# Latent attention: query and key expansion in 128-row products, one rotation for all heads, scores as three float32r products

### What does this kernel compute?

```python
# S = 512 tokens, 8 heads, NOPE = 64, ROPE = 32, V = 64, Q_LORA = 384, KV_LORA = 256
q  = (rms_norm(c_q, q_norm_g) @ w_uq).reshape(B, S, 8, 64 + 32)
q_nope, q_rope = q[..., :64], apply_rope(q[..., 64:], cos, sin)
kv = (rms_norm(c_kv, kv_norm_g) @ w_ukv).reshape(B, S, 8, 64 + 64)
k_nope, v = kv[..., :64], kv[..., 64:]
k_rope = apply_rope(k_r, cos, sin)                  # one for all heads
s = (q_nope . k_nope + q_rope . k_rope) * (64 + 32) ** -0.5
o = softmax(s) @ v
```

### What does the change do?

The query columns of a chunk (four heads of 96) are put in a new order when the weights are split: first the 64 plain columns of the four heads, then their 32 rotated ones. So each chunk gives three tiles of 128 rows: two with two heads' plain rows each, one with four heads' rows to be rotated. The rotated tiles of both chunks go to one pair of banks (`ur`) and are rotated together. The key's rotated columns are put three times beside one another, so that its tile of 128 rows holds four copies. Queries and keys are split into high and low parts, and the scores of two heads become twelve float32r products: three on row halves and three on row quarters for each head. The copy by GpSimd is gone, and the split of one more weight chunk is done in quarters within the attention.

```diff
         for c in range(2):
-            pl.unit(("uq", L, 2 * c), "a")
-            pl.unit(("uq", L, 2 * c + 1), "a")
-            for u in (2 * c, 2 * c + 1):
-                pl.rope["uq", L, u] = len(pl.rope) + 1
-            pl.add_chunk(("uq", L, c), QT, 2 * 2 * QK_MLA, ("uq", L, 2 * c + 1))
+            if c == 1:
+                pl.aside(("ur", L))
+            pl.unit(("uq", L, c), "ad")
+            pl.add_chunk(("uq", L, c), QT, 4 * QK_MLA, ("uq", L, c))
...
+        def query_put(t, c):
+            of = slot(t, c, QT, 4 * QK_MLA)
+            return (of[:, :, 0:4 * NOPE].rearrange("p k (h w) -> p k h w", h=4),
+                    of[:, :, 4 * NOPE:].rearrange("p k (h w) -> p k h w", h=4))
...
             if it["kind"] == "mla":
-                for b in range(2):
-                    got.append((b, 0, S, QM[0:QK_MLA, 2 * j + b, tok], KM[0:QK_MLA, 2 * j + b, :]))
+                for i, (q, k) in enumerate(((QNH, KNH), (QNH, KNL), (QNL, KNH))):
+                    for b in range(2):
+                        got.append((b, 0, S, q[rows_of(b), j, tok], k[rows_of(b), j, :], i == 0))
+                for q, k in ((QRH, KRH), (QRH, KRL), (QRL, KRH)):
+                    for b in range(2):
+                        rows = slice((2 * j + b) % 4 * ROPE, (2 * j + b) % 4 * ROPE + ROPE)
+                        got.append((b, 0, S, q[rows, j // 2, tok], k[rows, :], False))
...
-                pool.wait_ge(krope_ready, L + 1)
-                pool.wait_ge(acc_ready, pl.acc["ga", L, 1])
-                nc.gpsimd.tensor_copy(KM[NOPE:QK_MLA, :, :], KRO[NOPE:QK_MLA].broadcast_to([ROPE, HEADS, S])
-                                      ).then_inc(krope_copied, 1)
...
-                for u in range(4):
+                for u in range(2):
                     key = ("uq", L, u)
-                    c = pl.chunk["uq", L, u // 2]
+                    c = pl.chunk[key]
+                    weights(c)
+                    last = queries_expanded(c, pair(("ur", L))[:, u, :], 4 * NOPE)
+                    if u == 1:
+                        last.then_inc(acc_ready, 1)
                     take_pair(key)
-                    weights(c)
                     for m in range(2):
...
+                        last = queries_expanded(c, pair(key)[:, m, :], m * P)
                     last.then_inc(acc_ready, 1)
...
-                pe.wait_ge(rope_done, pl.rope["uq", L, 3])
-                pe.wait_ge(act_out, pl.act_out["uk", L, 1])
-                pe.wait_ge(krope_copied, L + 1)
+                pe.wait_ge(dve_out, pl.dve_out["uk", L, 1])
+                pe.wait_ge(krope_lo, L + 1)
+                pe.wait_ge(qrope_lo, L + 1)
                 attention(("mla", L), values_under)
...
-                    if 1 <= n - n0 < 5:
-                        hi_part(pl.chunk[filler_of[name]] + 2, n - n0 - 1)
+                    c, i = pl.chunk[filler_of[name]] + (1 if mla else 2), n - n0 - 1
+                    if 0 <= i < (8 if mla else 4):
+                        hi_part(c + i // 4, i % 4)
...
-                for u in range(4):
+                for u in range(2):
                     key = ("uq", L, u)
                     ready(key)
-                    took(key, nc.scalar.activation(QM[0:QK_MLA, 2 * u:2 * u + 2, :], pair(key)[0:QK_MLA], ACT.Copy,
-                                                   scale=MLA_SCALE))
-                    if u % 2:
-                        hi_of_chunk(pl.chunk["uq", L, u // 2] + 2)
+                    took(key, nc.scalar.activation(QNH[:, 2 * u:2 * u + 2, :], pair(key), ACT.Copy, scale=MLA_SCALE))
+                    if u == 0:
+                        hi_of_chunk(pl.chunk[key] + 2)
                 for u in range(2):
                     key = ("uk", L, u)
                     ready(key)
-                    for b in range(2):
-
-                        ins = nc.scalar.activation(KM[0:NOPE, 4 * u + b:4 * u + 4:2, :],
-                                                   pair(key)[b * NOPE:(b + 1) * NOPE], ACT.Copy)
-                    took(key, ins)
+                    took(key, nc.scalar.activation(KNH[:, 2 * u:2 * u + 2, :], pair(key), ACT.Copy))
+                    if u == 0:
+                        act.wait_ge(rope_done, pl.rope["ur", L])
+                        nc.scalar.activation(QRH[:, :, :], TMP[:, :, :], ACT.Copy, scale=MLA_SCALE
+                                             ).then_inc(qrope_hi, 1)
...
-                dve.wait_ge(krope_ready, L + 1)
-                for u in range(4):
-                    dve.wait_ge(act_out, pl.act_out["uq", L, u])
-                    if u % 2:
-                        lo_of_chunk(pl.chunk["uq", L, u // 2] + 2)
-                    rotate(QM[rows, 2 * u:2 * u + 2, :], rows, 2, mask_mla, rope_done, pl.rope["uq", L, u])
+                dve.wait_ge(krope_hi, L + 1)
+                tt(KRL[:, :], KRO[:, 0, :], KRH[:, :].bitcast(F32), ALU.subtract).then_inc(krope_lo, 1)
+
+                def low_queries(u):
+                    key = ("uq", L, u)
+                    dve.wait_ge(act_out, pl.act_out[key])
+                    nc.vector.scalar_tensor_tensor(
+                        out=QNL[:, 2 * u:2 * u + 2, :], in0=pair(key), scalar=MLA_SCALE,
+                        in1=QNH[:, 2 * u:2 * u + 2, :].bitcast(F32), op0=ALU.mult, op1=ALU.subtract
+                        ).then_inc(dve_out, 1)
+
+                low_queries(0)
+                lo_of_chunk(pl.chunk["uq", L, 0] + 2)
+                key = ("ur", L)
+                ready(key)
+                shuffled = mark(nc.vector.stream_shuffle(SQ[:, :, :], pair(key), mask_mla))
+                tt(TMP[:, :, :], pair(key), TAB[:, 2:3, :].broadcast_to([P, 2, S]), ALU.mult).then_inc(dve_out, 1)
+                dve.wait_ge(dve_step, shuffled)
+                link(tt(SQ[:, :, :], SQ[:, :, :], TAB[:, 3:4, :].broadcast_to([P, 2, S]), ALU.mult))
+                dve.wait_ge(dve_out, pl.dve_out[key])
+                tt(TMP[:, :, :], TMP[:, :, :], SQ[:, :, :], ALU.add).then_inc(rope_done, 1)
+                low_queries(1)
+                dve.wait_ge(qrope_hi, L + 1)
+                nc.vector.scalar_tensor_tensor(out=QRL[:, :, :], in0=TMP[:, :, :], scalar=MLA_SCALE,
+                                               in1=QRH[:, :, :].bitcast(F32), op0=ALU.mult, op1=ALU.subtract
+                                               ).then_inc(qrope_lo, 1)
+                for u in range(2):
+                    key = ("uk", L, u)
+                    dve.wait_ge(act_out, pl.act_out[key])
+                    tt(KNL[:, 2 * u:2 * u + 2, :], pair(key), KNH[:, 2 * u:2 * u + 2, :].bitcast(F32), ALU.subtract
+                       ).then_inc(dve_out, 1)
                 attention(("mla", L))
```

More of the change, by code:

```diff
@@ L131, in value, with aside @@
         self.val[key] = self.nval
-    def weigh(self, key):
+    def aside(self, key):
         self.event(key)
@@ L237, in make_plan @@
         for j in range(3):
-            pl.weigh(("wb", L, j))
+            pl.aside(("wb", L, j))
             pl.gemm(("in", L, j), "d")
-        pl.weigh(("wb", L, 3))
+        pl.aside(("wb", L, 3))
         for j in range(2):
@@ L251, in make_plan @@
         for c in range(2):
-            pl.unit(("uq", L, 2 * c), "a")
-            pl.unit(("uq", L, 2 * c + 1), "a")
-            for u in (2 * c, 2 * c + 1):
-                pl.rope["uq", L, u] = len(pl.rope) + 1
-            pl.add_chunk(("uq", L, c), QT, 2 * 2 * QK_MLA, ("uq", L, 2 * c + 1))
+            if c == 1:
+                pl.aside(("ur", L))
+            pl.unit(("uq", L, c), "ad")
+            pl.add_chunk(("uq", L, c), QT, 4 * QK_MLA, ("uq", L, c))
+        pl.rope["ur", L] = len(pl.rope) + 1
         for c in range(2):
-            pl.unit(("uk", L, c), "a")
+            pl.unit(("uk", L, c), "ad")
         pl.add_chunk(("ukv", L), KT_KV, 4 * CW, ("uv", L, 1))
@@ L289, in make_plan @@
         if j < 4:
-            pl.weigh(("catb", j))
+            pl.aside(("catb", j))
     pl.split(("catb",), KD)
@@ L427, in build_program @@
         C5 = place("C5", [P, 5, S], offset=prob_at)
-        QM = place("QM", [P, HEADS, S], offset=u_at)
-        KM = place("KM", [P, HEADS, S], offset=u_at + KD * S * 4)
+        QNH, QNL, KNH, KNL = (place(name, [P, HEADS // 2, S], F32R, offset=u_at + i * HEADS // 2 * S * 4)
+                              for i, name in enumerate(("QNH", "QNL", "KNH", "KNL")))
+        KRH, KRL = (place(name, [P, S], F32R, offset=arena_at + 4 * (8192 + i * S))
+                    for i, name in enumerate(("KRH", "KRL")))
+        QRH, QRL = (place(name, [P, 2, S], F32R, offset=arena_at + 4 * (15360 + 2 * i * S))
+                    for i, name in enumerate(("QRH", "QRL")))
         VM = view(6144, NT, S)
@@ L502, in build_program @@
         const_ok = sem("const_ok")
-        krope_copied = sem("krope_copied")
+        krope_hi = sem("krope_hi")
+        krope_lo = sem("krope_lo")
+        qrope_hi = sem("qrope_hi")
+        qrope_lo = sem("qrope_lo")
         w_hi = sem("w_hi")
```

(83 more changed lines are left out.)

### What does the profiler show before the change?

The page is one execution under the profiler, slowest core; times in us unless marked ns, Lnnn a source line. Parts: engine busy times, 40 slices in busy tenths (PEclk is TensorE's granted clock), DMA queues, the critical chain, the costliest instruction groups (busy, mean ns, idle before and its releaser), DMA issues.

```text
span 2265.9 us, 27761 instructions
## 1 busy us (share of the span) xinstructions
PE 2156.3 (95%) x11447; PEld 1757.2 (78%) x11447; DVE 1186.2 (52%) x1599; ACT 782.0 (35%) x1221; POOL 47.2 (2%) x77
## 2 busy tenths in 40 slices
PE   6999999899999998998999998999999998999997
PEld 4888887578888886676888886788688876888886
DVE  4655557655555558546334334776743446343334
ACT  3251434542251525533222223453733233222222
POOL 0101000000101000001000000000000000000000
PEclk9999999899999999998999999999999998999998
DMA  4313222012313222014322232134122222223321
GB/s 158 112 57 93 75 75 74 25 35 85 120 38 112 74 68 75 30 38 130 102 93 93 94 107 77 61 108 131 37 75 93 93 93 75 93 93 94 108 95 37
DMA packets 157278, 188.46 MB, mean 83 GB/s; under 512 B 4018, under 2 KB 147700, under 8 KB 157044
## 3 DMA queue, kind: packets, MB, share of 16 engines
q1 hardware_dynamic: 152256, 174.34, 24.3%
q0 software_dynamic: 4464, 12.47, 1.8%
q10 hardware_dynamic: 452, 0.15, 0.0%
HBM read 181.68 MB, written 7.36 MB: 83 GB/s over the span
## 4 chain that ended last, share of the span: by engine, by line
PE 88%; DVE 7%; ACT 3%; issue 1%; DMA 0%; SPq 0%; DVEq 0%; ACTq 0%
PE PS L845 25%; PE PS L847 25%; PE PS L846 25%; PE PS L929 4%; PE PS L941 3%; PE PS L970 3%; DVE TMP L1912 1%; DVE WL L1660 1%; PE PS L909 1%; DVE UL L1712 1%; PE PS L1048 1%; DVE X L1920 1%; ACT PR L1314 1%; DMA ARENA<-in_x 0%; ACT PR L1311 0%
## 5 line engine op out<-in xcount | busy, mean ns | idle before, releaser
L845 PE MATMUL PS<-UH,WH 128*128 128x512 f32 (+1 forms) x1712 | 680.9, 398 | 23.7 <-DVE UL L1712 15.3
L847 PE MATMUL PS<-UH,WL 128*128 128x512 f32 (+1 forms) x1712 | 672.1, 393 | 0.0
L846 PE MATMUL PS<-UL,WH 128*128 128x512 f32 (+1 forms) x1712 | 671.9, 392 | 0.0
L1242 ACT ACTIVATE WH<-WS 128x2048 fp32r<-128x2048 f32 (+1 forms) x111 | 209.6, 1888 | 644.4 <-PE PS L847 644.4
L845 PEld LDWEIGHTS PS<-UH,WH 128*128 128x128 f32 (+1 forms) x1712 | 324.4, 189 | 103.8 <-issue 25.7
L1660 DVE TENSOR_TENSOR WL<-WS,WH 128x2048 fp32r<-128x2048 f32 (+1 forms) x111 | 254.8, 2295 | 244.9 <-ACT WH L1242 244.7
L846 PEld LDWEIGHTS PS<-UL,WH 128*128 128x128 f32 (+1 forms) x1712 | 324.6, 190 | 69.1 <-issue 2.4
L847 PEld LDWEIGHTS PS<-UH,WL 128*128 128x128 f32 (+1 forms) x1712 | 323.8, 189 | 68.8
L1933 DVE TENSOR_TENSOR WL<-WS,WH 128x2048 fp32r<-128x2048 f32 x44 | 100.7, 2289 | 157.8 <-ACT WH L1396 157.8
L1396 ACT ACTIVATE WH<-WS 128x2048 fp32r<-128x2048 f32 x44 | 84.3, 1916 | 264.5 <-PE PS L847 264.5
L845 PE MATMUL PS<-HH,WH 128*128 128x512 f32 x352 | 137.1, 389 | 0.0
(11 more groups left out here) (252 smaller groups left out, 2728.9 us busy)
## 6 DMA issues: line engine op xcount, KB each, us to landing
WS<-in_ffn_w SPq DMA_DIRECT2D x66, 1024.0 KB, 5.2
WS<-in_w_in SPq DMA_DIRECT2D x64, 1024.0 KB, 5.3
WS<-in_w_out SPq DMA_DIRECT2D x8, 1024.0 KB, 5.0
WS<-in_w_gate SPq DMA_DIRECT2D x8, 1024.0 KB, 5.5
WS<-in_w_attn_out SPq DMA_DIRECT2D x4, 1024.0 KB, 5.1
WS<-in_w_lru_out SPq DMA_DIRECT2D x4, 1024.0 KB, 5.1
WS<-in_w_o SPq DMA_DIRECT2D x4, 1024.0 KB, 5.1
bias_skewed<-bias_rows POOLq DMA_DIRECT2D x1, 3072.0 KB, 13.5
```

The costliest lines, as they stand in the source:

```text
L845: nc.tensor.matmul(dst, sh, mh, start=start, stop=False, skip_group_check=True)
L846: nc.tensor.matmul(dst, sh, ml, start=False, stop=False, skip_group_check=True)
L847: return nc.tensor.matmul(dst, sl, mh, start=False, stop=stop, skip_group_check=True)
L1242: nc.scalar.activation(WH[:, c % 2, 0:kt * n], WS[:, c % 2, 0:kt * n], ACT.Copy).then_inc(w_hi, 1)
```

### What were the times without the change?

| what | value |
|---|---|
| time, median of 3 runs | 2267.39 us (2267.22 to 2267.95) |
| the profiled execution's own time | 2267.72 us |
| its span in the profile | 2265.9 us |
| TensorE products, busy | 2156.3 us (95%), 11447 instructions |
| VectorE, busy | 1186.2 us (52%), 1599 instructions |
| ScalarE, busy | 782.0 us (35%), 1221 instructions |
| chain that ended last, by engine | PE 88%, DVE 7%, ACT 3%, issue 1% |

### Faster or slower?

Run time stayed within half a per cent, down by 0.37%.

| | before | after |
|---|---|---|
| time, median | 2267.39 us (2266.65 to 2268.51, 5 runs) | 2258.83 us (2257.63 to 2261.45, 5 runs) |
| ratio after / before | | 0.9963, 95% interval 0.9951 to 0.9976 |
| the profiled execution's own time | 2267.72 us | 2261.45 us |
| its span | 2265.9 us | 2259.7 us |

The kernel became 8.6 us faster, where 33 us were forecast.

The account below looks back on a forecast made before the run. TensorE was taken to bound the attention, VectorE its start. Per layer, 11.5 us around the start plus 8 us of scores less 3 us gave 16.5 us, 33 us for both: 2234 us, between 2220 and 2254 us.

Parts of the forecast that it names:

- Nine fewer products: Ahead of the first score: nine fewer products at 0.23 us save another 2 us in each layer.
- The way from the first query chunk to the first score: Ahead of the attention: rotating all heads at once leaves about 16 us on VectorE and ScalarE, saving 7.5 us.
- The clock: First two attention items, 6.79 us where ordinary ones take 3.82 us: a shorter pause gives back about 2 us.
- The scores: In each attention item: six pairs at 0.23 us, 1.4 us, saving 0.5 us; 8 us a layer.
- Group ends and the moved split: In the attention: one more weight split, and group ends where VectorE may lag, take off 3 us.
- The strongest way to a slower kernel: In the scores: float32r halves and quarters do not overlap, 2.76 us an item, 2271 us; slower 0.06.

### Why was the prediction wrong?

The measured gain, 8.6 us, comes in the main from the one rotation for all heads: the first score starts about 5 us earlier in each layer, 18.1 to 18.3 us instead of 23.2 us after the last product of the first query chunk, and nine fewer products before it give 2 us more. This is read from the chains of waits of both kernels; no run put the four rotations back. Of these 7 us, 3.3 us are paid back in each layer: 1.6 us since TensorE runs at its lower clock for longer, 1.7 us inside the attention. The forecast missed because it counted gains in these last two places, and the main cause is the tile shapes of the scores, row halves and then row quarters between full products: the changes of shape take 0.4 us of each item, and with two shapes in the scores the clock came back only about 10 us behind the first score. With all twelve products on row halves, one shape, the kernel took 2248.45 us, 10.4 us less. Of the 12.6 us a layer by which the forecast was too high, 6.7 us lie in the attention, 3.6 us in the clock and 2.5 us in the way to the first score.

**Nine fewer products, 2 us a layer: right.** Nine at 0.23 us are 2.1 us, and the trace shows 2.2 us. That alone would show little, as the stretch of 400 us that holds them differs by up to 1.8 us between kernels that run the same code there.

**The way from the first query chunk to the first score, forecast at about 16 us: 18.1 and 18.3 us.** The mechanism was right: one rotation of four operations in place of the three that stood on this path. That it is the rotation and not the moved weight split was shown by putting the split back: the first score came no later, 18.1 us behind the first query chunk in the first layer, and the kernel took 2256.1 us against 2258.8 us. In the kernel before, this split stood on the path too, with 2.23 us; behind a single rotation VectorE has room for it. The path was wrong: the forecast counted VectorE and ScalarE alone, and left out that the second key unit on TensorE waits for the low part of the second queries, which VectorE makes only behind the rotation, so that TensorE stands still there for 2.5 us and then does the first half of the unit at half speed, 0.43 us a product. With TensorE kept busy by products that nobody reads, the first score came after 16.7 us. The forecast also took 7.5 us as saved, where 23.2 less 16 is 7.2.

**The clock, forecast to give 2 us back: it took 1.6 us.** This step failed. The forecast reasoned that a shorter pause costs less. One pause of 9.5 us became two of 2.5 and 2.4 us, and the granted clock went to the lower level, 1.2 GHz, all the same. After the single long pause the products were at half speed for 6.8 us; after the two short ones for 2.9 us and then 9.7 us in the first layer. The length of the pauses does not explain the 9.7 us: with all twelve products on row halves, and also with the rotated part of the scores left out, the same two pauses stood ahead of the first score, but the clock was back 3.2 to 3.3 us behind it, in both layers. With all on row halves, first score to first transposes took 11.3 us, 2.1 us less than before the change; about 0.5 us of that is the shorter scores (an estimate, from 1.59 against 1.82 us an item). With the two shapes alternating the clock was back only after 13.3 and 10.7 us. So what TensorE did behind the pause set how long the slow stretch lasted; whether it is the change of shape or the row quarters themselves, no run tells apart. Filling both pauses with products that nobody reads kept the granted clock at 1.00, brought the first score to first transposes from 14.8 or 15.0 us to 10.4 us, and the kernel to 2249.4 us. The Trainium skill's page TensorE: Matmul & The Clock Gate, Part 1, says that the array's clock is gated to one of two levels by recent activity; these rows agree, with 0.50 granted behind the pauses and 1.00 with the pauses filled.

**The scores, forecast at 1.4 us an item (two heads, 128 queries): 1.80 us.** This is the larger miss. The overlap that the forecast took from the dilated attention is real: two products on row halves, or on row quarters, follow the next two at 0.23 us. The term was mis-sized because it priced six equal pairs and left out that the item changes its tile shape, from value products to row halves, to row quarters, to full transposes. Each stretch of one shape costs about 0.2 us beyond its pairs: the weights of the new shape are loaded only after a gap, 0.36 us of idle load path. With the two shapes alternating, the same products took 2.58 us and the kernel 2283.4 us; with all twelve on row halves they took 1.59 us, and with the six on row halves alone 0.9 us. So 0.4 of the 0.5 us that float32r should have saved went into shape changes, and 1.91 us became 1.80 on the chain. The other 0.1 us was never there: from start to start the scores took 1.82 us before, not 1.91. The row of the dilated attention held a sign of the cost at the ends: its 16 passes took 1.09 us, where eight pairs at the 0.12 us that the forecast counts for 128 columns would be 0.96 us. The transposes behind the scores take 1.02 us from start to start instead of 0.97, so that an item takes 3.85 us where it took 3.82.

**Group ends and the moved split, 3 us taken off: right in kind, too large.** They took about 1 us a layer. TensorE waited for VectorE only 0.6 us in the first layer's attention, but from the last item's scores to the end of the attention it took 7.9 us instead of 7.5: before, VectorE took the first head's maximum while the second head's scores were still running (476.74 and 477.60 us); now both heads' scores end together, and the two maxima follow one another behind them (from 472.48 us). With half the score products left out VectorE held TensorE for 2.9 us, so shorter scores would have been paid in large part, not in full: 9.7 of 12.6 us.

**The strongest way to a slower kernel**, halves and quarters that do not overlap at 2.76 us of scores, did not happen: inside a shape the pairs follow at 0.23 us.

### What carries over to other kernels?

Price packed small products by stretches of one tile shape, not by products: here each further stretch cost 0.2 us, nearly a pair of 512 columns, so products of one shape belong together, and an operand laid out so that it needs no second shape can be worth more than one that fills fewer rows. A pause of TensorE costs more than its length: read the pitch of the products behind it, and when a change breaks one long pause into two short ones, count the slow stretch behind each. How long it lasts can hang on the products that follow: behind the same pauses it was 3.2 us here with scores of one tile shape and about 10 us with two. Before an item is credited with a gain, look at which engine stands next behind TensorE and how close.

### What did the runs show of the hardware?

- A stretch of one tile shape within TensorE shows about 0.1 us extra at its first pair and another 0.1 us before the next shape; three pairs of 512 columns took 0.9 us and six took 1.59 us, where 0.23 us each would be 0.69 and 1.38 us.
- The clock did not fall in the same way after every pause of the same length: in the second layer of the kernel whose scores alternate between the two shapes it stayed at the upper level through the pause of 2.52 us and the 2.37 us before the first score, whose first pair took 0.50 us there against 0.80 us in the first layer, and was at the lower level from the second pair on (granted 0.50, 0.5 us behind the first score).
- Behind the same two pauses of 2.52 and 2.37 us, the clock rose again 3.2 us after the first score when all twelve products of an item were on row halves, 3.2 to 3.3 us after it with six on row halves alone, 9.9 and 10.4 us after it with six on halves and six on quarters (first and second layer), though TensorE had products under way all that time.
